# The short convolution of the mixer: one ScalarE product and two VectorE multiply-adds in place of three ScalarE products and two GpSimd adds

### What does this kernel compute?

```python
def causal_dwconv(x, buf, w):
    k = w.shape[0]
    L = x.shape[1]
    xp = jnp.concatenate([buf.astype(x.dtype), x], axis=1)
    y = sum(xp[:, i:i + L] * w[i] for i in range(k))
    return y, xp[:, L:]

# in layer():
h = rms_norm(x, pre_mix_w)
p = h @ w_in                                   # q, k, v, g, B, C, hc, 512 columns each
...                                            # retention of q, k, v, gated with swish(g) -> o
yc, c_conv_new = causal_dwconv(cg * hc, c_conv, conv_w)   # conv_w has 3 taps
yc = bg * yc
x = x + rms_norm(jnp.concatenate([o, yc], axis=-1) @ w_out, post_mix_w)
...                                            # then the convolutional FFN
```

### What does the change do?

ScalarE makes one product (the third tap) where it made three, and then signals. VectorE does the other two taps, each as one multiply-add into yc, at the positions of `YAD`, ahead of the masked scores, the state update and the gated rows of the same position. GpSimd no longer adds; it still copies the two halo columns of z, now after the second multiply-add, and a new semaphore tells VectorE's multiplication with B that the copy is done.

```diff
--- before.py
+++ after.py
@@ -325,7 +325,7 @@
         s_psq = sem("s_psq"); s_paa = sem("s_paa"); s_ppw = sem("s_ppw"); s_pst = sem("s_pst"); s_add = sem("s_add")
         s_fsq = sem("s_fsq"); s_faa = sem("s_faa"); s_fpw = sem("s_fpw"); s_fhb = sem("s_fhb")
         s_ev = sem("s_ev"); s_v = sem("s_v"); s_th = sem("s_th"); s_hc = sem("s_hc"); s_trc = sem("s_trc"); s_rsq = sem("s_rsq"); s_rpw = sem("s_rpw")
-        s_cv = sem("s_cv"); s_y1 = sem("s_y1"); s_yc = sem("s_yc"); s_qr = sem("s_qr"); s_kte = sem("s_kte")
+        s_cv = sem("s_cv"); s_y1 = sem("s_y1"); s_zh = sem("s_zh"); s_yc = sem("s_yc"); s_qr = sem("s_qr"); s_kte = sem("s_kte")
         s_up = sem("s_up"); s_gt = sem("s_gt"); s_cu = sem("s_cu"); s_ca = sem("s_ca"); s_hi = sem("s_hi"); s_ho = sem("s_ho")
         s_a1 = sem("s_a1"); s_a2 = sem("s_a2"); s_ge = sem("s_ge"); s_am = sem("s_am")
         s_dn = sem("s_dn"); s_ysq = sem("s_ysq"); s_yaa = sem("s_yaa"); s_ypw = sem("s_ypw"); s_yst = sem("s_yst"); s_y = sem("s_y")
@@ -757,6 +757,13 @@
                     e.wait_ge(s_pTc, 5)
                     e.tensor_copy(out=z_s[:, :, 0:2], in_=cvec[:, 108:116].rearrange("p (r j) -> p j r", r=2))
                     e.tensor_copy(out=halo_s, in_=cvec[:, 116:180].rearrange("p (r c) -> p c r", r=2))
+                if n in YAD:
+                    j = YAD.index(n)
+                    w = 4 * t + j
+                    e.wait_ge(s_cv, w + 1)
+                    e.scalar_tensor_tensor(out=yc[:, j % 2, :], in0=z[:, j, 1:513], scalar=cwc(j, 1), in1=yc[:, j % 2, :], op0=ALU.mult, op1=ALU.add).then_inc(s_y1, 1)
+                    e.wait_ge(s_y1, w + 1)
+                    e.scalar_tensor_tensor(out=yc[:, j % 2, :], in0=z[:, j, 0:512], scalar=cwc(j, 0), in1=yc[:, j % 2, :], op0=ALU.mult, op1=ALU.add).then_inc(s_yc, 1)
                 if n in PMS:
                     s = PMS.index(n)
                     e.wait_ge(s_sc, 4 * t + s + 1)
@@ -879,6 +886,7 @@
                     elif kind == "b":
                         e.wait_ge(s_slot, done)
                         e.wait_ge(s_yc, 4 * t + i + 1)
+                        e.wait_ge(s_zh, 4 * t + i + 1)
                         e.tensor_tensor(out=mixc(i), in0=bank, in1=yc[:, i % 2, :], op=ALU.mult).then_inc(s_mix, 1)
                     if n in NRM and t + 1 < NT:
                         u = pre_unit(t + 1, NRM.index(n))
@@ -1086,9 +1094,7 @@
                     if w >= 1:
                         e.wait_ge(s_yc, w)
                     e.wait_ge(s_z, w + 1)
-                    e.activation(out=yc[:, j % 2, :], in_=z[:, j, 2:514], func=AF.Identity, scale=cwc(j, 2))
-                    e.activation(out=conv_t[:, 0, :], in_=z[:, j, 1:513], func=AF.Identity, scale=cwc(j, 1))
-                    e.activation(out=conv_t[:, 1, :], in_=z[:, j, 0:512], func=AF.Identity, scale=cwc(j, 0)).then_inc(s_cv, 1)
+                    e.activation(out=yc[:, j % 2, :], in_=z[:, j, 2:514], func=AF.Identity, scale=cwc(j, 2)).then_inc(s_cv, 1)
 
             def sines(n0, nb, dst, cos_arg, sin_arg):
                 c3 = cos_arg[:, n0 * 64:(n0 + nb) * 64].rearrange("p (n i) -> p n i", i=64)
@@ -1296,12 +1302,8 @@
                     rsqrt(st_a, PRE_S, DEC, s_aa, s_pw)
                 if n in YAD:
                     j = YAD.index(n)
-                    w = 4 * t + j
-                    e.wait_ge(s_cv, w + 1)
-                    e.tensor_tensor(out=yc[:, j % 2, :], in0=yc[:, j % 2, :], in1=conv_t[:, 0, :], op=ALU.add).then_inc(s_y1, 1)
-                    e.tensor_copy(out=(z[:, j, 0:2] if t < NT - 1 else zfin[:, j, :]), in_=z[:, j, 512:514])
-                    e.wait_ge(s_y1, w + 1)
-                    e.tensor_tensor(out=yc[:, j % 2, :], in0=yc[:, j % 2, :], in1=conv_t[:, 1, :], op=ALU.add).then_inc(s_yc, 1)
+                    e.wait_ge(s_yc, 4 * t + j + 1)
+                    e.tensor_copy(out=(z[:, j, 0:2] if t < NT - 1 else zfin[:, j, :]), in_=z[:, j, 512:514]).then_inc(s_zh, 1)
                 if n in RPW:
                     w = 4 * t + RPW.index(n)
                     e.wait_ge(s_ah, w + 1)
```

### What did one profiled run look like?

The page is one execution under the profiler, slowest core; times in us unless marked ns, Lnnn a source line. Parts: engine busy times, 40 slices in busy tenths (PEclk is TensorE's granted clock), DMA queues, the critical chain, the costliest instruction groups (busy, mean ns, idle before and its releaser), DMA issues.

```text
span 2044.5 us, 34320 instructions; the slowest of 8 cores (2021.2 to 2044.5 us)
## 1 busy us (share of the span) xinstructions
PE 1944.0 (95%) x10334; PEld 911.0 (45%) x10334; DVE 1091.0 (53%) x1923; ACT 826.5 (40%) x1669; POOL 544.9 (27%) x1003
## 2 busy tenths in 40 slices
PE   4798999898898999999999999999999999999998
PEld 2344445444344444444444454444444444444443
DVE  6844645448454574376267337527726725743542
ACT  3444434345344553254155225415505514532431
POOL 4543644536444121022022002102201201210100
PEclk9999999999999999999999999999999999999999
DMA  9755465666869794376167337617716734742521
GB/s 181 170 138 100 93 132 76 140 135 129 188 111 183 263 312 142 113 240 196 58 218 211 99 101 246 184 65 249 233 62 193 246 106 164 230 144 94 154 83 64
DMA packets 148598, 319.34 MB, mean 156 GB/s; under 512 B 72680, under 2 KB 74544, under 8 KB 148416
## 3 DMA queue, kind: packets, MB, share of 16 engines
q1 hardware_dynamic: 139328, 284.64, 45.9%
q0 software_dynamic: 9088, 32.51, 11.3%
HBM read 281.64 MB, written 77.34 MB: 176 GB/s over the span
## 4 chain that ended last, share of the span: by engine, by line
PE 84%; DMA 7%; DVE 3%; POOL 3%; issue 2%; ACT 1%; DVEq 0%; ACTq 0%; POOLq 0%; SPq 0%
PE GA L600 15%; PE RR L600 14%; PE GB L600 13%; PE GB L615 11%; PE RR L615 5%; PE GA L615 5%; DMA f_d<-po 5%; PE GA L549 4%; PE GB L549 3%; PE GA L554 3%; PE GB L554 3%; PE GB L566 1%; DMA slab<-w_in 1%; PE GA L566 1%; PE PX L402 1%
## 5 line engine op out<-in xcount | busy, mean ns | idle before, releaser
L955 DVE SCALAR_TENSOR_TENSOR yc<-tmp,cvec,yc 128x512 f32<-128x512 f32 x256 | 192.2, 751 | 258.5 <-ACT yc L1188 258.3
L600 PE MATMUL GA<-hT,slab 128*128 128x512 bf16 x1408 | 321.0, 380 | 0.0
L600 PE MATMUL RR<-hT,slab 128*128 128x512 bf16 x1408 | 320.0, 379 | 0.0
L600 PE MATMUL GB<-hT,slab 128*128 128x512 bf16 x1280 | 290.9, 379 | 0.0
L1342 POOL COPY tmp<-halo_f 128x2 f32<-128x2 f32 x256 | 123.4, 482 | 464.5 <-DVE yc L959 464.5
L600 PEld LDWEIGHTS GA<-hT,slab 128*128 128x128 bf16 x1408 | 136.3, 98 | 161.7 <-issue 1.4
L600 PEld LDWEIGHTS RR<-hT,slab 128*128 128x128 bf16 x1408 | 136.0, 98 | 161.0
L959 DVE SCALAR_TENSOR_TENSOR yc<-tmp,cvec,yc 128x512 f32<-128x512 f32 x256 | 189.9, 742 | 0.8
L600 PEld LDWEIGHTS GB<-hT,slab 128*128 128x128 bf16 x1280 | 123.6, 98 | 146.4
L910 DVE TENSOR_SCALAR st_y<-st_y 128x1 f32<-128x1 f32 (+1 forms) x33 | 5.1, 153 | 341.6 <-ACT junk L1171 341.6
L1157 ACT ACTIVATE qrot<-yc 128x512 bf16<-128x512 f32 x256 | 161.1, 629 | 16.3 <-DVE yc L959 16.2
(11 more groups left out here) (359 smaller groups left out, 3099.2 us busy)
## 6 DMA issues: line engine op xcount, KB each, us to landing
slab<-wug_d SPq DMA_DIRECT2D x256, 512.0 KB, 4.4
f_d<-po SPq DMA_DIRECT2D x32, 512.0 KB, 5.7
wug_d<-w_ug POOLq DMA_DIRECT2D x32, 512.0 KB, 6.5
xr<-xp SPq DMA_DIRECT2D x32, 512.0 KB, 6.1
x_d<-xr SPq DMA_DIRECT2D x32, 512.0 KB, 5.7
xr<-x_d SPq DMA_DIRECT2D x32, 512.0 KB, 4.1
yp<-xr SPq DMA_DIRECT2D x32, 512.0 KB, 2.6
xa<-xp SPq DMA_DIRECT2D x30, 512.0 KB, 5.9
```

What stands on the lines that cost most here:

```text
L600: x = e.matmul(pair[:, u * 512:(u + 1) * 512], lhsT=wugv[:, q % NWUG, u, k, :], rhs=hT[:, t % 2, :, k, :], start=(k == 0), stop=(k == 7))
L955: e.scalar_tensor_tensor(out=a, in0=up[:, 1:513], scalar=fwc(c, 1), in1=a, op0=ALU.mult, op1=ALU.add).then_inc(s_a1, 1)
```

### How long did it take before?

| | |
|---|---|
| time, median of 3 runs | 2048.81 us (2047.79 to 2082.44) |
| the profiled execution | 2046.01 us, span of its slowest core 2044.5 us |
| busy, share of the span | PE 95%, DVE 53%, ACT 40%, POOL 27% |
| chain that ended last | PE 84%, DMA 7%, DVE 3%, POOL 3%, issue 2%, ACT 1% |
| 2 to 683 us (phase one) | PE 593.3 us of 681 busy, DVE 373.4, ACT 289.0, POOL 333.0 |
| 548 to 594 us (feature positions of the seventh tile) | PE 44.1 us of 46 busy, DVE 34.9, ACT 26.0, POOL 29.8 |

### What was predicted before the run?

TensorE was taken to set the pace in phase one, busy 44.1 of 46 us. Stalls of 1.3 + 2.9 us with some slower matmuls, 4.2 to 5.6 us a tile, gave 30 to 45 us, taken as 36: 2085 us, range 2060 to 2108.

### Did it help?

New time over old: 1.0276, so slower.

The changed kernel took 2103.78 us (median of four runs, 2103.01 to 2108.75). Against the kernel before the ratio is 1.0276, with a 95% interval of 1.0249 to 1.0303: slower by 2.8%, 55 us more than 2048.81. The profiled execution took 2108.75 us.

A forecast was written before the change was run, and what follows sets the result against it.

The forecast's parts named there:

- VectorE has room for the work: Phase one: VectorE, busy 34.9 of 46 us, fits two multiply-adds of about 0.75 us each, 6 us per tile, into idle time.
- ScalarE's and GpSimd's relief is worth almost nothing: Phase one: taking two products per channel group from ScalarE and two adds from GpSimd gains almost nothing; neither holds TensorE there.
- way to the other side: Head norm: ScalarE and GpSimd late more often than waits show, relief shortens that chain, stalls shrink into existing waits; 2040 us.
- The wait at position 25: TensorE's transposes of the gated rows: 4.7 us until these are ready, TensorE there after 1.8, a stall of about 2.9 us.
- The wait at position 21: TensorE's state product, already waiting 0.19 us for masked scores: 1.5 us of multiply-adds ahead make a stall of about 1.3 us.
- The first tile as one that waits anyway: First of eight tiles: it waits on weights anyway; the eight tiles together give 30 to 45 us.
- Slow matmuls: After the stall for the gated rows: eight matmuls took 3.30 us after a 3.17 us stall, so up to 1.4 us more.

### Why was the forecast too small?

The main cause of the outcome, 2.8% slower: VectorE works through its list in order, and the change put two multiply-adds, which themselves wait for ScalarE, ahead of two small pieces of work that TensorE was about to need. Of the 36 numbered positions of a tile of 512 rows, these stand at 20 (the masked scores, needed at 21) and 24 (the gated rows, needed at 25). With the multiply-adds moved behind those two and nothing else altered, the kernel took 2048.74 us, 1.0012 times the kernel before (0.9998 to 1.0025), against 1.0276 for the change.

The forecast named this mechanism and these two places. It took 36 us, 2085 us in all, and so held a change within 2% for the likeliest case (0.58, against 0.40 for slower); 2103.78 us lies near the upper end of its range of 2060 to 2108. What failed is the size of two terms of its sum.

- **That VectorE has room for the work, and that ScalarE's and GpSimd's relief is worth almost nothing: right, as far as the two together go.** VectorE's 30 us more and the others' 34 and 88 us less came to a ratio of 1.0012 where the order did not harm. The forecast's way to the other side, a time of 2040 us because the relief shortens a chain that TensorE waits for, did not show, in that run or in the change.
- **The wait at position 25, forecast at 2.9 us a tile: right, its make-up only in part.** It measured 3.14 us, on the undisturbed cores in every tile. The forecast counted the product behind the squares, 1.5 us of multiply-adds and 1.1 us of gated rows. With ScalarE's product made ahead of its squares the wait was still 1.93 us in five of the eight tiles and the time 2073.63 us: the product's place is worth 1.2 us of the 3.14, the multiply-adds another 1.2 (1.93 less 0.72), and the 0.72 was there already, in these five tiles of the kernel before.
- **The wait at position 21, forecast at 1.3 us a tile: the first term that failed, 10 us forecast and 18.6 measured with what came at the neighbouring positions.** At position 21 itself the wait is 2.22 us. The forecast took the 0.19 us by which TensorE already waited off the 1.5 us of multiply-adds. A wait that exists means that there is no slack, so all of the 1.5 comes on top. And the multiply-adds wait for ScalarE here too, 0.42 us. 0.19 + 1.5 + 0.42 is 2.1. With the multiply-adds of position 20 alone put behind, this wait is 0.18 or 0.19 us in the third to the eighth tile.
- **The first tile as one that waits anyway: wrong for position 25, right in part for 21.** On the six undisturbed cores the first tile waited 1.2 to 1.8 us at position 21 before and 2.2 to 2.7 after, and at position 25 0.55 us before and 3.14 or 3.15 after.
- **Slow matmuls, "up to 1.4 us" for a stall: right in kind, too small in sum, the second and larger term that failed.** Beside eight tiles of 1.3 and 2.9 us, the 36 us left 2.4 us for them (6.6 beside seven tiles). TensorE was busy 19.4 us longer for the same matmuls. After a wait of 3.14 us eight matmuls took 3.04 us where 1.89 is usual, and almost every wait at position 25 was followed by such matmuls, 62 of 64 over all cores and tiles; so were 14 of the 56 shorter waits at position 21 in the second to the eighth tile. The granted clock of the cores lay between 0.985 and 0.990 before and between 0.976 and 0.983 after (leaving out two cores with a long slow stretch of their own). Matmuls of 512 columns at about half their usual pace in phase one, counted one by one in the two traces, make 13.6 of the 19.4 us; the rest is not traced to single matmuls. The Trainium skill, "TensorE: Matmul & The Clock Gate", section "HAM oscillation — how this bites in real kernels", describes a matmul kernel in which the wait of every step sends TensorE back to half clock. This trace agrees, with VectorE instead of a transfer as the cause: 3.04 us for eight matmuls behind the wait and 1.89 for the next eight, at granted clocks of 0.60 and 1.00.

The sum, then: 21.0 us of waits for the gated rows, 18.6 for the masked scores (15 of them at position 21 by the run in which only that position was set right, the rest at the neighbours), 19.4 of slower matmuls, less 5.2 of all else, of which shorter other waits make 4.0. It makes the 53.8 us by which the six undisturbed cores' spans grew. Against the forecast's 36, counted over eight tiles, that is 8.2 more for the masked scores, 2.2 less for the gated rows (23.2 forecast), 17.0 more for slow matmuls, and 5.2 less for what the forecast left out. The waits alone are 1.9% of the time; by this sum they would have kept the change within 2%, and the slower matmuls carried it over.

Set right alone, either position left a ratio of 1.0127 or 1.0130, so each is worth about half, and the two do not hide behind each other. The slow matmuls do not add up: on the same six cores TensorE was busy 5.3 us longer with the wait at position 21 alone, 8.1 with that at 25 alone, and 19.4 with both. The traces show part of it: alone, the wait at 25 of the same 3.14 us was followed by slow matmuls in 46 of 64 cases, with the wait at 21 some 12 us ahead of it in 62. The wait at 21 did not change in that way (17 of 56 alone, 14 with both). Why the one makes the other dearer stays open.

### What carries over to other kernels?

Before work is moved to an engine that has room, look at what stands behind it in that engine's list and who waits for that. Here 1.5 us of multiply-adds ahead of a result that TensorE needed next cost 2.0 us a tile at one place, with their own wait of 0.42 us, and 1.2 us at the other, beside the wait that they passed on; behind the two results they cost nothing. Count with the moved work whatever it itself waits for, since a wait in an in-order list is passed on to all that follows. Where TensorE already waits in the trace, add the new work to that wait, do not take the wait off it (what may come off is idle time of the receiving engine just ahead of that result, 0.26 us at position 24 here), and allow for slower matmuls behind the longer ones.

### What did the runs show of the hardware?

The cost of a wait of TensorE was not proportional to it. Behind 3.14 us the four transposes took 0.59 us and the next eight matmuls 3.04 us in the tile shown, where 0.39 and 1.89 are usual. Behind shorter waits the next matmuls were mostly, but not always, at their usual pace: of the changed kernel's waits at position 21 (2.22 us in most tiles) 14 of 56 were followed by slow ones, and of those of 1.93 us, with ScalarE's product made first, none of 40. On the core shown the eight matmuls behind such a wait took 1.89 us in the third tile (wait 2.22 us) and 3.36 in the sixth:

```profile
532.60 0.38 PE L486 MATMUL RR<-v_sb,kte 128*128 128x128 bf16 x4 [2.23 <-DVE Pm L770]
...
533.57 3.36 PE L554 MATMUL GB<-hT,slab 128*128 128x512 bf16 x8
```

What tells the two apart is not shown; other waits stand close to them.

A multiply-add with both tensors in SBUF usually took 0.75 us, but 1.19 beside a GpSimd addition, which took 1.11 instead of 0.67 (the last tile after):

```profile
695.69 1.19 DVE L764 SCALAR_TENSOR_TENSOR yc<-z,cvec,yc 128x512 f32<-128x512 f32 x1 [0.17 <-ACT yc L1097]
...
696.29 1.11 POOL L1261 TENSOR_TENSOR qrot<-tmp 128x256 bf16<-128x256 bf16 x1
```

The Trainium skill, "SBUF — State Buffer", section "Who interferes with whom", says that a VectorE instruction with two SBUF inputs contends with a GpSimd instruction that reads SBUF. The trace agrees with these two numbers; with most of the 32 multiply-add pairs at 0.75 us it plays no part in the sum.
